# Layer-1 scale third and half of the gate third of the modulation moved from TensorE to running sums on VectorE

**Profile.** The page is one execution under the profiler, slowest core; times in us unless marked ns, Lnnn a source line. Parts: engine busy times, 40 slices in busy tenths (PEclk is TensorE's granted clock), DMA queues, the critical chain, the costliest instruction groups (busy, mean ns, idle before and its releaser), DMA issues.

```text
span 1387.9 us, 17569 instructions
## 1 busy us (share of the span) xinstructions
PE 1352.7 (97%) x7011; PEld 1061.8 (77%) x7011; DVE 613.3 (44%) x1017; ACT 487.5 (35%) x806; POOL 61.7 (4%) x81
## 2 busy tenths in 40 slices
PE   5999999999999999999999899999999999999997
PEld 2567767767777777778888688888889889988885
DVE  3344644553322643337443532533434444443445
ACT  4224233222222422234334563333433333333333
POOL 3000000000100001000200100000000000001000
PEclk9999999999999999999999999999999999999999
DMA  9999767767777447752755343444422222226453
GB/s 373 393 402 360 273 215 246 288 220 253 276 268 246 147 149 271 247 174 70 245 180 181 112 135 118 131 136 122 119 79 77 61 67 71 75 63 221 147 156 129
DMA packets 70753, 260.14 MB, mean 187 GB/s; under 512 B 8584, under 2 KB 8712, under 8 KB 69392
## 3 DMA queue, kind: packets, MB, share of 16 engines
q1 hardware_dynamic: 64944, 237.58, 50.1%
q0 software_dynamic: 5584, 21.37, 4.5%
q10 hardware_dynamic: 144, 0.07, 0.0%
HBM read 251.05 MB, written 7.93 MB: 187 GB/s over the span
## 4 chain that ended last, share of the span: by engine, by line
PE 92%; DMA 3%; DVE 2%; issue 1%; POOL 1%; ACT 1%; SPq 0%; DVEq 0%; ACTq 0%; POOLq 0%
PE gemm L446 18%; PE gemm L448 18%; PE gemm L447 18%; PE ada_bank L521 4%; PE attended L621 3%; PE scores L603 3%; PE gemm L418 3%; PE gemm L420 3%; PE gemm L419 3%; PE turned L567 3%; PE ada_bank L543 2%; PE scores L606 2%; DMA ada<-in_ada_all 2%; PE ada_bank L419 1%; PE ada_bank L420 1%
## 5 line engine op out<-in xcount | busy, mean ns | idle before, releaser
L1229 DVE TENSOR_TENSOR w_lo<-w_raw,w_hi 128x1024 fp32r<-128x1024 f32 x246 | 303.5, 1239 | 463.4 <-ACT w_hi L886 462.8
L446 PE MATMUL gemm<-w_hi,act_lo 128*128 128x512 f32 x1146 | 458.6, 400 | 0.8 <-DVE w_lo L1229 0.8
L448 PE MATMUL gemm<-w_hi,act_hi 128*128 128x512 f32 x1146 | 447.3, 390 | 0.0
L447 PE MATMUL gemm<-w_lo,act_hi 128*128 128x512 f32 x1146 | 446.8, 390 | 0.0
L886 ACT ACTIVATE w_hi<-w_raw 128x1024 fp32r<-128x1024 f32 x246 | 258.2, 1056 | 402.0 <-PE gemm L448 336.6
L446 PEld LDWEIGHTS gemm<-w_hi,act_lo 128*128 128x128 f32 x1146 | 215.4, 188 | 58.1 <-issue 15.1
L448 PEld LDWEIGHTS gemm<-w_hi,act_hi 128*128 128x128 f32 x1146 | 215.1, 188 | 46.5
L447 PEld LDWEIGHTS gemm<-w_lo,act_hi 128*128 128x128 f32 x1146 | 215.6, 188 | 42.0
L942 ACT ACTIVATE prob<-scores,nmax 128x384 f32<-128x384 f32 (+1 forms) x96 | 49.1, 511 | 229.4 <-DVE nmax L1370 185.7
L1376 DVE COPY probT<-turned 128x384 f32<-128x384 f32 (+1 forms) x96 | 44.6, 465 | 71.1 <-PE turned L567 71.0
L603 PE MATMUL scores<-kT,qT 128*128 128x384 f32 (+1 forms) x192 | 63.8, 417 | 0.0
(11 more groups left out here) (258 smaller groups left out, 1467.1 us busy)
## 6 DMA issues: line engine op xcount, KB each, us to landing
w_raw<-in_w_all SPq DMA_DIRECT2D x249, 512.0 KB, 3.6
ada<-in_ada_all SPq DMA_DIRECT2D x192, 512.0 KB, 7.5
gate_bc<-gate_scratch POOLq DMA_DIRECT2D x4, 1024.0 KB, 6.7
st<-x_scratch POOLq DMA_DIRECT2D x4, 768.0 KB, 4.9
x_scratch<-u POOLq DMA_DIRECT2D x3, 768.0 KB, 4.5
u<-in_x_sample SPq DMA_DIRECT2D x2, 1024.0 KB, 8.0
bias<-in_bias_all POOLq DMA_DIRECT2D x2, 1024.0 KB, 10.0
st<-in_x_sample POOLq DMA_DIRECT2D x4, 512.0 KB, 8.8
```

Of the source, the lines that this page charges most:

```text
L446: pe.matmul(bank_[:], alo, whi[:, kk], start=first, stop=False)
L447: pe.matmul(bank_[:], ahi, wlo[:, kk], start=False, stop=False)
L448: last = pe.matmul(bank_[:], ahi, whi[:, kk], start=False, stop=end)
L1229: dve.tensor_tensor(w_lo[:, r, 0:width], w_raw[:, r, 0:width], hi_slot(w)[:, 0:width].bitcast(F32), ALU.subtract).then_inc(lo_ready, 1)
```

**Old kernel.**

| what | value |
|---|---|
| device time, median of three | 1388.84 us (1388.49 to 1389.47) |
| profiled execution | 1389.77 us, its span 1387.9 us |
| TensorE busy | 1352.7 us, 97% |
| VectorE busy | 613.3 us, 44% |
| ScalarE busy | 487.5 us, 35% |
| visits: L521, TensorE matmuls of 128x512 on 32 columns | 512, busy 61.6 us |
| DMA | 260.14 MB, mean 187 GB/s |
| granted TensorE clock | 0.998 |

**Task.**

```python
def adaln(c, w, b):                      # w: 2048 x 6144
    m = jax.nn.silu(c) @ w + b
    shift, scale, gate = jnp.split(m, 3, axis=-1)
    return shift[:, None], scale[:, None], gate[:, None]
...
for i in range(DEPTH):                   # once with c_ctx for context, once with c for latents
    shift, scale, gate = adaln(c, ada_ws[i], ada_bs[i])
    h = rmsnorm(x, norms[i]) * (1.0 + scale) + shift
    ...                                  # layer 0: attention A and B; layer 1: latent attention
    x = x + gate * out
```

**Modification.** The gate third of layer 0 and the shift third of layer 1 stay on TensorE, as does the first half of layer 1's gate third (rows 0 to 1023 of the weights): 20 visits instead of 32. For the whole scale third of layer 1 and the second half of its gate third, VectorE multiplies each slot by the value of its partition in each of the two vectors and adds it to a running sum of 128x1024, one for each vector and each half of the columns. When a half of the columns is done, TensorE adds the 128 partitions with a matmul against a column of ones that stands in column 0 or 1. The scale third is summed during attention A and B, the gate part during the second chunk of layer 1's latent projection and its gate product. The ring of seven becomes one of three for VectorE and one of four for TensorE; the gate part has its own ring and sums in memory that the modulation ring held before. Semaphores are declared for them, and later waits on the count of finished rows are raised to match.

```diff
 SPC = KT * CH // SLOT
 KPS = SLOT // CH
 RAW_RING, HI_RING, ADA_RING = 6, 3, 7
+V_RING, P_RING = 3, 4
+V_HALF = KT
+V_GATE = KT // 2
 SLICES = KT // KPS
 HALVES = 2 * KT
 EPS = 1e-6
...
         w_hi = sb("w_hi", [P, HI_RING, SLOT], F32R)
         ada_at = top[0]
         ada = sb("ada", [P, ADA_RING, SLOT])
+        v_ring, p_ring = ada[:, 0:V_RING], ada[:, V_RING:V_RING + P_RING]
+        gate_acc = sb("gate_acc", [P, 2, 2, SLOT], F32, at=ada_at)
+        gate_ring = sb("gate_ring", [P, V_RING, SLOT], F32, at=ada_at + 4 * SLOT * 4)
         gate_bc = sb("gate_bc", [P, 2, D], F32, at=ada_at)
         fnorm = sb("fnorm", [P, D], F32, at=ada_at + 2 * D * 4)
         w_hi_ql = sb("w_hi_ql", [P, LAST, SLOT], F32R, at=ada_at + 2 * D * 4)
...
         ss = sb("ss", [P, 16]); ms = sb("ms", [P, 16]); rstd = sb("rstd", [P, 16])
         mhalf = sb("mhalf", [P, 16])
         begun = sb("begun", [P, 32])
+        column = sb("column", [P, 2, 32])
+        acc = [rows[:, 0:2, :], u[:, 0:2, D - CH:D]]
         nmax = sb("nmax", [P, 4]); rsum = sb("rsum", [P, 4]); rinv = sb("rinv", [P, 4])
         assert top[0] <= nc.sbuf_usable_end, top[0] - nc.sbuf_usable_end
         stage = [st[:, 0], st[:, 1]]
...
         block = ctx.enter_context(nc.Block())
         VISIT = 4
-        VISIT_AFTER = [W_A + i * 2 * SPC + j for i in range(N_A) for j in range(1, 2 * SPC, 2)] \
-            + [W_B + i * 4 * SPC + j for i in range(N_B) for j in range(1, 3 * SPC, 3)]
+        visits = {}
+        for i in range(N_A):
+            for q in range(4):
+                visits[W_A + i * 2 * SPC + 4 * q + 3] = 4 * i + q
+        for q in range(SPC):
+            visits[W_B + 3 * q + 2] = SPC + q
+        for q in range(4):
+            visits[W_B + 4 * SPC + 3 * q + 2] = 2 * SPC + q
+        P_END = VISIT * len(visits)
+
+
+        sums_in_a = {5: 0, 6: 1}
+        sums_in_b = [{3 * q + 1: q for q in range(SPC)}, {2 * q: q for q in range(SPC)}]
+        sums_at = []
+        for i in range(N_A):
+            sums_at += [W_A + i * 2 * SPC + j for j in (5, 6, 8, 9, 11, 12, 13, 15)]
+        for i in range(N_B):
+            sums_at += [W_B + i * 4 * SPC + j for j in sums_in_b[i]]
+        gate_sums_at = [W_QL + SPC + j for j in range(1, SPC)] + [W_G + j for j in (5, 6, 7)] \
+            + [W_G + SPC + j for j in range(6)]
         def hi_slot(w):
...
             load_w(W_A - 1)
+            def load_visit(visit):
+                for p in range(VISIT * visit, VISIT * (visit + 1)):
+                    need(sp, p_used, p + 1 - P_RING)
+                    at = 2 * HALVES + p if p < 2 * HALVES else 3 * HALVES + p
+                    sp.dma_start(p_ring[:, p % P_RING, :], t_in["ada_all"][at]).then_inc(p_in[p % P_RING], 16)
+
+            def load_sum(v):
+                need(sp, v_used, v + 1 - V_RING)
+                at = 4 * HALVES + 2 * (v % KT) + v // KT
+                sp.dma_start(v_ring[:, v % V_RING, :], t_in["ada_all"][at]).then_inc(v_in[v % V_RING], 16)
+
+            def load_gate_sum(v):
+                need(sp, gv_used, v + 1 - V_RING)
+                at = 5 * HALVES + 2 * (KT - V_GATE + v % V_GATE) + v // V_GATE
+                sp.dma_start(gate_ring[:, v % V_RING, :], t_in["ada_all"][at]).then_inc(gv_in[v % V_RING], 16)
+
             for w in range(W_A, W_A + 2):
                 load_w(w)
-            for a in range(2 * HALVES, 2 * HALVES + ADA_RING):
-                load_ada(a)
-            for v, slot in enumerate(VISIT_AFTER):
-                before = VISIT_AFTER[v - 1] + RAW_RING if v > 0 else W_A + 1
-                for w in range(before + 1, slot + RAW_RING + 1):
-                    load_w(w)
-                first = 2 * HALVES + VISIT * v + ADA_RING
-                for a in range(first, min(first + VISIT, 6 * HALVES)):
-                    load_ada(a)
-            for w in range(VISIT_AFTER[-1] + RAW_RING + 1, W_END):
+            sp.wait_ge(ada_used, 2 * HALVES)
+            load_visit(0)
+            for v in range(V_RING):
+                load_sum(v)
+            for w in range(W_A + 2, W_END):
                 load_w(w)
+                slot = w - RAW_RING
+                if slot in visits and visits[slot] + 1 < len(visits):
+                    load_visit(visits[slot] + 1)
+                for v in range(V_RING, 2 * V_HALF):
+                    if sums_at[v - V_RING] == slot:
+                        load_sum(v)
+                if slot == W_QL + SPC - 2:
+                    for v in range(V_RING):
+                        load_gate_sum(v)
+                for v in range(V_RING, 2 * V_GATE):
+                    if gate_sums_at[v - V_RING] == slot:
+                        load_gate_sum(v)
             for t in range(NT):
                 out = t_out["y_prompt"][0] if t == 0 else t_out["y_sample"][0, (t - 1) * P:t * P, :]
...
                     if j == LAST + 1:
                         turn_batch(11)
-            def ada_k(a, k, third):
-
-                if k == 0:
-                    need(pe, rows_free, third)
+            def ada_visit(slot):
+
+                if slot not in visits:
+                    return
+                visit = visits[slot]
+                third = visit // SPC
+                count = SPC if third < 2 else SPC // 2
+                place = visit % SPC
+                if place == 0:
+                    need(pe, rows_free, ROWS_0 + (0, 2, 3)[third])
                     need(pe, slice_copied, SLICES)
+                for kk in range(2):
+                    k = 2 * place + kk
+                    for half in range(2):
+                        p = VISIT * visit + 2 * kk + half
+                        landed(pe, p_in, p)
+                        for gg in range(2):
+                            g = 2 * half + gg
+                            last = pe.matmul(AD[32 * g:32 * g + 32, :], silu_c[:, k, :],
+                                             p_ring[:, p % P_RING, gg * CH:(gg + 1) * CH], start=(k == 0),
+                                             stop=(k == 2 * count - 1), tile_position=(0, 32 * g))
+                        last.then_inc(p_used, 1)
+
+            def add_partitions(bank_, half, sums):
+
+                for gg in range(2):
+                    g = 2 * half + gg
+                    for v in range(2):
+                        last = pe.matmul(bank_[32 * g:32 * g + 32, :], column[:, v, :], sums[v][gg],
+                                         start=(v == 0), stop=(v == 1), tile_position=(0, 32 * g))
+                return last
+
+            def scale_sums(half):
+
+                pe.wait_ge(column_set, 1)
+                pe.wait_ge(v_used, V_HALF * (half + 1))
+                need(pe, rows_free, ROWS_0 + (1, 4)[half])
+                add_partitions(AD, half, [[a[:, gg, :] for gg in range(2)] for a in acc]).then_inc(summed, 1)
+
+            def gate_sums():
+
+                pe.wait_ge(gv_used, 2 * V_GATE)
+                pe.wait_ge(x_free, X_QN)
                 for half in range(2):
-                    at = a + (2 * k + half)
-                    landed(pe, ada_in, at)
-                    r = at % ADA_RING
-                    for gg in range(2):
-                        g = 2 * half + gg
-                        last = pe.matmul(AD[32 * g:32 * g + 32, :], silu_c[:, k, :],
-                                         ada[:, r, gg * CH:(gg + 1) * CH],
-                                         start=(k == 0), stop=(k == KT - 1), tile_position=(0, 32 * g))
-                    last.then_inc(ada_used, 1)
-
-            def ada_visit(a, k, third):
-
-                if k % 2 == 1:
-                    ada_k(a, k - 1, third)
-                    ada_k(a, k, third)
+                    last = add_partitions(S[0], half, [[gate_acc[:, half, v, gg * CH:(gg + 1) * CH]
+                                                        for gg in range(2)] for v in range(2)])
+                last.then_inc(summed, 1)
             def ada_slice(e, visits):
...
                         score(n0, 0, 0, 0)
                         score(n0 + 1, 0, 1, 0)
                     chunk_slot((w0 + j), j % SPC, m + (NT * (j // SPC)))
-                    if j % 3 == 1:
-                        ada_visit(((2 + N_A + i) * HALVES), ada_beside(j)[0], (ROWS_0 + N_A + i))
+                    if i == 0 and j == 0:
+                        scale_sums(0)
+                    if i == 1 and j == 19:
+                        scale_sums(1)
+                    ada_visit(w0 + j)
                     if 1 <= j < 5:
                         h = j - 1
                         need(pe, evac, m)
...
                     if i == 0 and j == 0:
                         pe.wait_ge(evac, M_KR + 1)
                         turn_out(X_KROW, [krot[0:ROPE, t * P:(t + 1) * P] for t in range(NT)], P, ROPE)
-
+                    if i == N_GATE - 2 and j == 0:
+                        gate_sums()
+
+            pe.wait_ge(rows_free, ROWS_0 + 6)
             pe.wait_ge(qn_ready, N_A * NT + NT)
```

(94 more changed lines are left out.)

**Predicted.** The prediction took TensorE to bound the kernel where the change acts. 1388.8 - 23.3 (visits removed) + 8 (sum calls) + 1 (new waits and bursts of loads) = 1374.5, rounded to 1375 us, range 1369 to 1383.

**Outcome.** Run time went down by 1.3%.

The changed kernel takes 1371.40 us (median of four runs, 1371.07 to 1371.66) against 1389.05 us before (four runs, 1388.49 to 1389.47). The ratio is 0.9873, 95% interval 0.9856 to 0.9890: 17.65 us less.

What follows compares the result with a forecast made beforehand.

Steps and rivals of the forecast that it cites:

- TensorE sets the end, so its time counts in full: From 143 to 262 us TensorE is busy 117.96 of 119 us, VectorE 66.60, so TensorE time is traded for VectorE time.
- Twelve visits at 1.94 us are 23.3 us: Modulation visits on TensorE fall from 32 to 20, each 1.94 us on the path, giving back 23.3 us.
- The sum calls at about 8 us: Sixteen added TensorE calls that add partitions: 3.9 us at 0.24 each, 13.9 us at 0.87 each, likeliest about 8 us.
- A product of about 1.23 us on VectorE, hidden: 96 products of 128x1024 moved to VectorE, about 1.23 us each, about 118 us in all, nearly all hidden.
- The allowance of 1 us for new waits: 1 us added for new waits in the attention units and for ring loads coming in bursts of four.
- The way to the slower side: Products queued ahead of probability copies, maxima and splits hold TensorE up 0.3 us each, 29 us; about 1402 us; slower 0.06.

**Why the prediction was right, and where a term was off.**

**The main cause.** The kernel got 17.65 us faster (1389.05 to 1371.40 us) because twelve of 32 modulation visits left TensorE, which is busy 97% of the time. Each visit held it for 1.94 us, 23.3 us in all, and the matmuls that add the partitions took 5.8 us of that back. 23.3 - 5.8 = 17.5 us. Blocks of matmuls of the same shape, put back at twelve places without any other work, made the kernel 23.8 us slower (1395.15 us), which shows that it was the matmul time. That kernel kept the new order of loads and the separate rings, and it took 5.2 us more than the old kernel, about the 5.8 us of the sum matmuls that it had besides; so loads and rings gave no more than the 1 us to which the times compare.

**TensorE sets the end, so its time counts in full: right.** TensorE's busy time fell by 18.0 us and its idle time by less than 1 us. The removed time did not turn into waits.

**Twelve visits at 1.94 us are 23.3 us: right.** Twelve blocks put back cost 23.8 us. With only the scale third summed on VectorE and the gate third wholly on TensorE, which is four visits more and one place of sums less, the kernel took 1377.37 us, 6.0 us more, where 4 x 1.94 - 1.96 = 5.8 us was to be expected.

**The sum calls at about 8 us: too high, the term that was mis-sized.** These are the sixteen matmul calls by which TensorE adds the 128 partitions of the running sums. The prediction bounded them by 0.24 us a call, as in a visit, and 0.87 us a call, as on the whole array, and took a value between, because the calls stand two deep on one column group before they move on. The three places where they stand took 1.94, 1.93 and 1.96 us, 5.8 us together. The reason given for the middle value did not hold: a visit also has two calls on each column group, and the place with eight calls on four groups took 1.96 us, much as a visit with its 1.94 us, though its two calls on a group come one behind the other. What made a call of the other two places dearer, 0.49 us, was that they use only two of the four groups: a place starts one instruction on each group in use every 0.43 to 0.45 us, four times, whether two groups work or four. With eight calls on four groups in place of four on two, the place took 1.96 us and the kernel 1371.29 us, against 1371.40. Blocks with more or fewer than two calls on a group were not measured. The Trainium skill, "TensorE: Matmul & The Clock Gate", Part 3: Packing small matmuls, says that matmuls with few output columns, placed in distinct parts of the array, run at the same time; the trace agrees, with 1.94 us on two groups and 1.96 us on four. The same section has matmuls start strictly in the order of the program. In the source the calls alternate between the sums in rows and those in u, but in the trace the four instructions that read rows all start in the first two waves, by about 326.5 us, and the first that reads u at 326.87 us. Whether the instructions had this order already when they reached the engine, the trace doesn't show.

**A product of about 1.23 us on VectorE, hidden: right in the main.** A product is one slot of weights times a value for each partition, added to the running sum. It took 1279 ns, 4% more. The first of each sum has one tensor and no addend and took 746 ns. The Trainium skill, "VectorE: DVE Perf Modes", The perf-mode tier table, puts an fp32 operation of one tensor in SBUF with a scalar at twice the rate of one of two tensors; the trace agrees in kind, 746 ns for the first product against 1235 ns for the split, which subtracts one tensor of the same size from another. With 88 of the 96 products left out VectorE was busy 619.8 us instead of 721.4, and the kernel took 1371.82 us, no faster.

**The allowance of 1 us for new waits: not needed.** TensorE waited for VectorE 4.7 us at the attention outputs and 0.8 us at the low parts, before and after. This 1 us, 2.2 us of the sum calls and the 0.5 us by which 1374.5 was rounded up to 1375 come to 3.7 us, and the prediction was 3.6 us too high.

**The way to the slower side** had the products, in order ahead of the probability copies and maxima, hold TensorE up by 0.3 us each, 29 us in all. None of it came: the waits did not grow, and leaving 88 products out gained nothing. The products do stand ahead of the copies, but the kernel makes copies and maxima at least one unit of attention before they are read and splits two slots before. In one case read from the trace a product ended at 182.78 us, the copy behind it at 183.25, and TensorE read the copy at 187.79 us. Even where VectorE is busy 28.87 of 32 us, TensorE is busy all 32.00.

**What to carry to other kernels.**

Where one engine is busy nearly all the time, price a change by that engine's blocks from the timeline, from the start that the next instruction would have had to the one it had; here such a sum, 17.5 us, met the measured gain of 17.65 us. Reducing over partitions was dear on TensorE when it was done slot by slot with two useful columns, 23.3 us for twelve visits, and cheap when VectorE kept a running sum and TensorE added partitions once, 5.8 us. VectorE could take the work because, as far as the trace shows, it runs ahead of need by more than the added operation: a copy was ready 4.5 us before it was read, and a product takes 1.28 us. How little room would have done, no run shows. Do not price matmuls on 32 columns by their number: with two calls on a group, four calls on two groups took as long as eight on four. So fill all four groups, since leaving two of them idle saves nothing.

**What the hardware showed that was not expected.**

- Eight calls of 128x512 in fp32 on four column groups take 1.96 us and four calls on two groups 1.94 us, with the two calls on each group one behind the other in the program. I had expected that order to cost.
- The weight matmuls right behind such a block start a little further apart: the first two 0.34 us (327.84 to 328.18), and the first eight steps 1.97 us (327.84 to 329.81), where eight steps ahead of the block take 1.81 us (323.86 to 325.67). It is not peculiar to these blocks: behind the short matmuls of an attention unit, in the kernel before, eight steps take 1.94 us (325.42 to 327.36). This may be why the twelve blocks put back cost 23.8 and not 23.3 us: in its trace only three of them stand right before weight matmuls, and three times 0.16 us is 0.5 us. The two groups of runs differ by more than that, 0.9 us for the same kernel, so it stays open.
- VectorE at 90% busy (28.87 of 32 us) beside a full TensorE at granted clock 1.00 and DMA at 229 GB/s slowed TensorE not at all: with and without the gate part on VectorE the kernel runs 143 matmul instructions in those 32 us.
